# DeltaNet's chunks in two lanes of two heads, each with its own scratch; z kept in the branch's output tile; a plan that separates latency from issue time

**Profiler page.** How to read it: one execution, slowest core, us unless ns; L and a number is a source line. 1 busy time by engine, 2 the same in 40 slices (tenths; PEclk the granted TensorE clock), 3 DMA queues, 4 the chain that set the end, 5 groups by cost and what they waited for, 6 DMA issues and landing times.

```text
span 3097.3 us, 56481 instructions; the slowest of 8 cores (3074.0 to 3097.3 us)
## 1 busy us (share of the span) xinstructions
PE 2539.5 (82%) x18696; PEld 1240.5 (40%) x18960; DVE 1659.1 (54%) x2583; ACT 1710.5 (55%) x2561; POOL 619.1 (20%) x781
## 2 busy tenths in 40 slices
PE   2878797688889784999977788966987988759997
PEld 0334444444435341444433344444433444324443
DVE  3777723636554443555567775064465444445555
ACT  3755543268888885222355555333888888822223
POOL 1544421210010101111035443122000100012110
PEclk7987887589999896999989877956998998879999
DMA  5963563041022002665498543703211200056644
GB/s 136 106 66 36 52 101 84 2 67 18 11 28 23 15 10 59 85 87 72 104 159 81 56 50 40 158 2 57 23 16 17 26 13 15 13 95 91 72 71 163
DMA packets 391117, 184.39 MB, mean 60 GB/s; under 512 B 334016, under 2 KB 352704, under 8 KB 390848
## 3 DMA queue, kind: packets, MB, share of 16 engines
q0 software_dynamic: 327600, 82.50, 29.5%
q1 hardware_dynamic: 63248, 98.27, 10.1%
HBM read 220.22 MB, written 42.34 MB: 85 GB/s over the span
## 4 chain that ended last, share of the span: by engine, by line
PE 61%; issue 11%; DVE 10%; ACT 9%; DMA 5%; POOL 3%; DVEq 0%; POOLq 0%; ACTq 0%; another core or an unknown queue 0%; SPq 0%
PE ps L2534 19%; PE ps L2735 6%; PE ps L2544 6%; PE ps L2556 4%; PE ps L2577 4%; PE ps L2582 3%; PE ps L2744 3%; PE ps L2564 3%; PE ps L2591 2%; DVE s_dacc L2016 2%; PE ps L2350 2%; ACT s_wv L1878 2%; ACT s_pe L1899 1%; PE ps L2433 1%; DMA s_wb<-w_in 1%
## 5 line engine op out<-in xcount | busy, mean ns | idle before, releaser
L2534 PE MATMUL ps<-s_hT,s_wb 128*128 128x512 bf16 x2610 | 638.9, 383 | 16.2 <-POOLq L1568 9.3
L2534 PEld LDWEIGHTS ps<-s_hT,s_wb 128*128 128x128 bf16 x2688 | 255.8, 99 | 327.5 <-issue 44.8
L1646 POOL DMA_DIRECT2D s_wb<-w_in x254 | 226.7, 895 | 747.4 <-PE ps L2534 221.8
L1955 ACT ACTIVATE s_sg<-ps,s_bgh 128x512 f32<-128x512 f32 x192 | 131.9, 687 | 429.3 <-PE ps L2534 429.3
L2156 DVE TENSOR_TENSOR s_run<-s_run,s_spb 128x1024 bf16<-128x1024 bf16 (+3 forms) x288 | 173.8, 604 | 316.1 <-PE ps L2582 214.5
L1864 ACT ACTIVATE s_ez<-ps 128x1024 f32<-128x1024 f32 (+2 forms) x320 | 285.5, 892 | 97.8 <-PE ps L2568 53.0
L1878 ACT ACTIVATE s_wv<-ps 128x1024 bf16<-128x1024 f32 (+2 forms) x320 | 284.3, 895 | 58.0 <-PE ps L2582 52.9
L1871 ACT ACTIVATE s_spb<-s_ez 128x1024 bf16<-128x1024 f32 (+2 forms) x320 | 297.2, 929 | 5.7 <-DVE s_run L2156 0.7
L2016 DVE SCALAR_TENSOR_TENSOR s_dacc<-s_dxin,s_dncw,s_dacc 128x512 f32<-128x512 f32 x288 | 257.2, 904 | 59.1 <-ACT s_dacc L1774 47.1
L2350 PE MATMUL ps<-s_hT,s_wb 128*128 128x512 bf16 x992 | 247.9, 398 | 35.7 <-DMA s_wb<-w_in 22.2
L2544 PE MATMUL ps<-s_hT,s_wb 128*128 128x512 bf16 x984 | 247.7, 404 | 15.3 <-DVE s_dPTm L2093 7.3
(11 more groups left out here) (258 smaller groups left out, 3849.8 us busy)
## 6 DMA issues: line engine op xcount, KB each, us to landing
s_wb<-w_in POOLq DMA_DIRECT2D x252, 256.0 KB, 5.4
gs<-s_fst SPq DMA_DIRECT2D x64, 256.0 KB, 3.5
s_kg<-gs SPq DMA_DIRECT2D x64, 256.0 KB, 7.2
s_xt<-xT SPq DMA_DIRECT2D x4, 2048.0 KB, 10.7
s_oRT<-xT SPq DMA_DIRECT2D x4, 2048.0 KB, 10.1
zs<-s_fst SPq DMA_DIRECT2D x64, 128.0 KB, 2.7
s_fst<-zs SPq DMA_DIRECT2D x64, 128.0 KB, 2.3
s_wout<-w_out POOLq DMA_DIRECT2D x16, 256.0 KB, 9.4
```

The costliest lines, as they stand in the source:

```text
L1646: pool.dma_start(out=wbp[w["slot"]][:, 0:w["rows"], 0:n], in_=wsrc[nm][l, :, c0:c0 + n].rearrange("(k p) n -> p k n", p=128)).then_inc(SE( ...
L2534: i = pe.matmul(ps[b][:, :], lhsT=wb(w)[:, k, :], rhs=hT[:, k, tsl(u)], start=(k == 0), stop=(k == 7))
```

**Starting point.**

- median of 3 runs: 3100.46 us (3097.03 to 3233.05)
- the profiled execution's own time: 3099.18 us
- span of the slowest core in it: 3097.3 us (all cores 3074.0 to 3097.3)
- mean granted TensorE clock: 0.874 on that core, 0.880 and 0.879 by die
- PE busy: 2539.5 us (82%)
- ACT, DVE, POOL busy: 1710.5 us (55%), 1659.1 us (54%), 619.1 us (20%)
- DeltaNet's part matrices (`s_dPTm`) on the engines: 168 to 2104 us, in two stretches, one per layer
- chain that ended last: PE 61%, issue 11%, DVE 10%, ACT 9%, DMA 5%, POOL 3%

**Task.**

```python
qkv = silu(causal_depthwise_conv(concat([dn_q, dn_k, dn_v]), dn_conv_w[l]))
cq, ck, cv = split(qkv, 3)                        # cq, ck are l2-normalised per head
g_log = -exp(dn_a_log[l]) * softplus(dn_a + dn_dt_bias[l]);  beta = sigmoid(dn_b)
...
gc = cumsum(g)                                     # within a chunk of 64
decay = exp(where(tril, gc[..., :, None] - gc[..., None, :], -inf))
lower = where(strict, (k_beta @ k.T) * decay, 0.0)
t_inv = triangular_solve(eye + lower, eye)         # per head and chunk
u = t_inv @ v_beta
w = t_inv @ (k_beta * exp(gc)[..., None])
a_intra = where(tril, (q @ k.T) * decay, 0.0)
def step(state, xs):                               # 32 chunks, one after the other
    v_new = u_c - w_c @ state
    o = (q_c * exp(g_c)[..., None]) @ state + a_c @ v_new
    state = state * exp(g_last) + (k_c * exp(g_last - g_c)[..., None]).T @ v_new
...
o_dn = merge_heads(rmsnorm(o_dn, dn_norm_g[l])) * silu(dn_z)
```

**Patch.**

`chunk_part` becomes two lanes, one for each pair of heads, with their own `rk`, `gj`, `rb`, `bg`, `ed`, `dd`, `Pm`, `PTm`, `Tt`, `kbg` and `vb`. The tiles `gb`, `gb2` and `egcb` stay shared: the front of a part, which uses them, is taken by one lane at a time (`D["front"]`). The exponentials for q move to a lane of their own, `eg_lane`, and the products of the front ask for 1 or 2 free banks where they asked for 3. `LT` is written over `dd`. Silu(z) is written into `obT`, which the norm's last product then overwrites, so the two `zsT` buffers and the wait of z for the norms of block bt - 2 go. The plan's clocks change: an estimate on ACT or DVE occupies its engine for 0.09 or 0.07 us less, and a PE result is seen 0.24 us after its end instead of 0.15; some PE estimates in other stages are smaller. The matmuls and the other instructions stay the same in number and size. Below, the diff is cut to its core; the tile names that only gain an index are left out.

```diff
-        self.clk[eng] = s + us
+        self.clk[eng] = s + us - {"act": 0.09, "dve": 0.07}.get(eng, 0.0)
         if out:
-            self.at[out] = s + us + (0.15 if eng == "pe" else 0.06)
+            self.at[out] = s + us + (0.24 if eng == "pe" else 0.07)
...
-        weave(P, [scan_part(D), chunk_part(D), norm_lane(D), ksq_lane(D), silu_lane(D), cp_lane(D), tap_lane(D), z_lane(D), mm_lane(D), fill_ev_lane(D), fill_lane(D)])
+                 scratch={}, out_free={}, hist={}, S=None, q_conv=[], q_z=[], eg=[], fp={}, front=0, cps=[], taps=[], ks=[], norms=[])
+        weave(P, [scan_part(D), chunk_part(D, 0), chunk_part(D, 1), eg_lane(D), norm_lane(D), ksq_lane(D), silu_lane(D), cp_lane(D), tap_lane(D), z_lane(D), mm_lane(D), fill_ev_lane(D), fill_lane(D)])
...
-            while bt >= 2 and (bt - 2, 3) not in D["zr"]:
-                yield lambda: (bt - 2, 3) in D["zr"]
-            yield ("act", [u["p"]["mm"], D["zr"].get((bt - 2, 3))], 0, "silu")
+            yield ("act", [u["p"]["mm"]], 0, "silu")
             D["q_z"].pop(0)
-            z = P.unit("d_z", l=l, h=h, bt=bt, p=u["p"], free=D["zr"].get((bt - 2, 3)))
+            z = P.unit("d_z", l=l, h=h, bt=bt, p=u["p"])
             D["z"][bt, h] = z["z"] = read(u["p"])
-            P.est("act", 0.59, [u["p"]["mm"], z["free"]], z["z"], "silu")
+            P.est("act", 0.59, [u["p"]["mm"]], z["z"], "silu")
...
-    def chunk_part(D):
+    def chunk_part(D, g):
         l = D["l"]
+        hs = (2 * g, 2 * g + 1)
+        V = {}
...
-                while not all((bt, h) in D["q"] for h in hs) or (bt >= 2 and bt - 2 not in D["out_free"]):
-                    yield lambda: not (not all((bt, h) in D["q"] for h in hs) or (bt >= 2 and bt - 2 not in D["out_free"]))
-                A = dict(l=l, bt=bt, g=g, hs=hs, par=bt % 2, prev=D["scratch"], out_free=D["out_free"].get(bt - 2, []))
-                D["scratch"] = A
-                V = A["prev"]
-                kw = dict(A=A)
-                e1p = V["e1"]["mm"] if V else None
-                yield ("dve", [e1p], 3)
-                P.unit("c_gb", **kw)
-                A["gb"] = dv()
-                P.est("dve", 0.69, [e1p], A["gb"])
-                yield ("pe", [A["gb"]], 3)
-                P.unit("c_gm", **kw)
-                A["gcb"], A["e0"], A["e1"] = product(), product(), product()
-                P.est("pe", 1.25, [A["gb"], A["gcb"]["free"]], A["gcb"]["mm"])
-                P.est("pe", 1.0, [A["e0"]["free"]], A["e0"]["mm"])
-                P.est("pe", 1.0, [A["e1"]["free"]], A["e1"]["mm"])
...
-                yield ("pe", [*A["k_in"], A["gb2"]], 3)
-                A["nb"] = product()
-                P.unit("c_nb", **kw)
-                P.est("pe", 1.0, [A["gb2"], A["nb"]["free"]], A["nb"]["mm"])
-                A["kk"], A["kq"] = product(), product()
-                P.unit("c_kk", **kw)
-                P.est("pe", 0.5, [*A["k_in"], A["kk"]["free"]], A["kk"]["mm"])
-                P.est("pe", 0.5, [A["kq"]["free"]], A["kq"]["mm"])
...
+            while not all((bt, h) in D["q"] for h in hs) or (bt >= 2 and bt - 2 not in D["out_free"]) or D["front"]:
+                yield lambda: all((bt, h) in D["q"] for h in hs) and (bt < 2 or bt - 2 in D["out_free"]) and not D["front"]
+            A = dict(l=l, bt=bt, g=g, hs=hs, par=bt % 2, prev=V, fp=D["fp"], out_free=D["out_free"].get(bt - 2, []))
+            D["fp"], D["front"] = A, 2
+            kw = dict(A=A)
+            A["q_in"] = [D["q"][bt, h] for h in hs]
+            A["out_wait"] = A["out_free"]
+            e1p = A["fp"]["e1"]["mm"] if A["fp"] else None
+            yield ("dve", [e1p], 0)
+            P.unit("c_gb", **kw)
+            A["gb"] = dv()
+            P.est("dve", 0.69, [e1p], A["gb"])
+            yield ("pe", [A["gb"]], 1)
+            A["gcb"] = product()
+            P.unit("c_gm", **kw)
+            P.est("pe", 0.85, [A["gb"], A["gcb"]["free"]], A["gcb"]["mm"])
+            D["eg"].append(A)
...
+            A["k_in"] = [D["k"][bt, h] for h in hs]
+            yield ("pe", [*A["k_in"]], 2)
+            A["kq"], A["kk"] = product(), product()
+            P.unit("c_kk", **kw)
+            P.est("pe", 0.45, [*A["k_in"], A["kq"]["free"]], A["kq"]["mm"])
+            P.est("pe", 0.45, [A["kk"]["free"]], A["kk"]["mm"])
+            yield ("dve", [A["kq"]["mm"], A["dd"]], 0)
+            A["aT"] = read(A["kq"])
+            P.unit("c_at", **kw)
+            P.est("dve", 0.69, [A["kq"]["mm"], A["dd"]], A["aT"])
+            yield ("dve", [A["kk"]["mm"], A["aT"]], 0)
+            A["LT"] = read(A["kk"])
+            P.unit("c_lt", **kw)
+            P.est("dve", 0.69, [A["kk"]["mm"], A["aT"]], A["LT"])
+            yield ("pe", [A["gb2"]], 1)
+            A["nb"] = product()
+            P.unit("c_nb", **kw)
+            P.est("pe", 0.53, [A["gb2"], A["nb"]["free"]], A["nb"]["mm"])
+            D["front"] -= 1
+            yield ("dve", [A["nb"]["mm"], A["LT"]], 0)
+            A["Pm"] = read(A["nb"])
+            A["T"] = dv()
+            P.unit("c_pm", **kw)
+            P.est("dve", 0.69, [A["nb"]["mm"], A["LT"]], A["Pm"])
+            P.est("dve", 0.69, [A["Pm"]], A["T"])
+            yield ("pe", [A["Pm"]], 1)
+            A["pt"] = product()
+            P.unit("c_pt", **kw)
+            P.est("pe", 0.5, [A["Pm"], A["pt"]["free"]], A["pt"]["mm"])
+            yield ("act", [A["pt"]["mm"]], 0)
+            A["PTm"] = read(A["pt"])
+            P.unit("c_pc", **kw)
+            P.est("act", 0.6, [A["pt"]["mm"]], A["PTm"])
+            L0 = dict(Pm=A["Pm"], PTm=A["PTm"], T=A["T"], tb=0)
+            for lev in range(1, 6):
+                L = dict(lev=lev, prev=L0, A=A, tb=1 - L0["tb"])
+                yield ("pe", [L0["Pm"], L0["PTm"]], 2 if lev < 5 else 1)
...
+            while "qg" not in A:
+                yield lambda: "qg" in A
+            D["out"][bt, g] = V = A
+            for h in hs:
+                D["qkv_free"][bt, h] = [A["qg"][1], A["qsq"], A["kq"]["mm"], A["kp"]["mm"], A["vp"]["mm"], A["gj"]]
+
+    def eg_lane(D):
+        for n in range(8):
+            while len(D["eg"]) <= n:
+                yield lambda: len(D["eg"]) > n
+            A = D["eg"][n]
+            F = A["fp"]
+            A["eg"] = []
+            for s in range(2):
+                e = "e" + "01"[s]
+                yield ("pe", [A["gb"]], 1)
+                A[e] = product()
+                P.unit("c_ge", A=A, s=s)
+                P.est("pe", 0.53, [A[e]["free"]], A[e]["mm"])
+                yield ("act", [A[e]["mm"], F["qg"][1] if F else None], 0, "exp")
+                A["eg"].append(read(A[e]))
+                P.unit("c_eg", A=A, s=s)
+                P.est("act", 0.59, [A[e]["mm"]], A["eg"][s], "exp")
+            yield ("pool", [A["eg"][1], *A["out_free"]], 0)
+            A["qg"] = [po(), po()]
+            P.unit("c_qg", A=A)
+            P.est("pool", 2.5, [A["eg"][0]], A["qg"][1])
+            D["front"] -= 1
+            yield ("act", [*A["q_in"], *A["out_free"]], 0)
+            A["qsq"] = ac()
+            P.unit("c_qs", A=A)
+            P.est("act", 1.06, [*A["q_in"], *A["out_free"]], A["qsq"])
...
-            D["zr"][N["bt"], 3] = N["ob"]
...
-            zsT = [sb(f"dzs{i}", [128, 4, TC], BF16, ph) for i in range(2)]
...
-            rk, gj, rb, bg, ed = [sb("d" + n, [128, 2, 4], F32, ph) for n in ("rk", "gj", "rb", "bg", "ed")]
+            rk, gj, rb, bg, ed = [[sb(f"d{n}{i}", [128, 2, 4], F32, ph) for i in range(2)] for n in ("rk", "gj", "rb", "bg", "ed")]
             gb = sb("dgb", [128, 8, 64], F32, ph)
             gb2 = sb("dgb2", [128, 8, 64], F32, ph)
-            dd = sb("ddd", [128, 8, 64], F32, ph)
-            LT = sb("dLT", [128, 8, 64], F32, ph)
+            dd = [sb(f"ddd{i}", [128, 8, 64], F32, ph) for i in range(2)]
             egcb = [sb(f"degcb{i}", [128, 8, 64], F32, ph) for i in range(2)]
-            Pm = sb("dPm", [128, 8, 64], BF16, ph)
-            PTm = sb("dPTm", [128, 8, 64], BF16, ph)
-            Tt = [sb(f"dTt{i}", [128, 8, 64], BF16, ph) for i in range(2)]
-            kbg = sb("dkbg", [128, 8, 128], BF16, ph)
-            vb = sb("dvb", [128, 8, 128], BF16, ph)
+            Pm = [sb(f"dPm{i}", [128, 8, 64], BF16, ph) for i in range(2)]
+            PTm = [sb(f"dPTm{i}", [128, 8, 64], BF16, ph) for i in range(2)]
+            Tt = [[sb(f"dTt{i}{j}", [128, 8, 64], BF16, ph) for j in range(2)] for i in range(2)]
+            kbg = [sb(f"dkbg{i}", [128, 8, 128], BF16, ph) for i in range(2)]
+            vb = [sb(f"dvb{i}", [128, 8, 128], BF16, ph) for i in range(2)]
...
-                pool.tensor_tensor(out=obT[:, :, ot], in0=ntmp[:, :, :], in1=zsT[N["par"]][:, :, t],
+                pool.tensor_tensor(out=obT[:, :, ot], in0=ntmp[:, :, :], in1=obT[:, :, ot],
...
-                act.activation(out=zsT[u["bt"] % 2][:, u["h"], :], in_=ps[u["p"]["b"]][:, :],
+                act.activation(out=obT[:, u["h"], u["bt"] * TC:(u["bt"] + 1) * TC], in_=ps[u["p"]["b"]][:, :],
...
```

(198 more changed lines are left out.)

159 lines of the change are left out of this document (18 added, 141 removed).

**Forecast.** It took one chain of short steps, poorly covered by fill matmuls, to bound the DeltaNet stage. PE at 90% busy saves 72 us a layer, plus a few for the clock: 3100 - 150 = 2950 us, range 2875 to 3035 us.

**After the run.** The kernel now needs 5.4% less time.

| | kernel before | changed kernel |
|---|---|---|
| the profiled execution's own time | 3099.18 us | 2928.22 us |
| median of 4 runs | 3102.16 us (3097.03 to 3233.05) | 3057.27 us (2928.22 to 3152.31) |
| ratio, 95% interval | | 0.9458 (0.9418 to 0.9498) |
| DeltaNet stage, layer 0 and layer 1 | 550.9 and 554.7 us | 467.9 and 471.3 us |
| stage with the stick-breaking branch, layer 0 and 1 | 609.5 and 608.2 us | 609.6 and 601.4 us |

Three of the four runs of the changed kernel behind its median fell in the chip's slower state, in which one die or both are granted a lower clock; the ratio leaves such runs out, and by it the kernel takes about 0.9458 x 3100 = 2932 us.

A forecast was written before the change was run, and what follows sets the result against it.

The forecast's parts named there:

- No engine is full; the chain of short steps and its cover by the fill jobs bound the stage: DeltaNet stage, 560 us a layer: PE idles some 121 us; 8 serial chunk parts and the scan, badly covered by fill matmuls.
- The plan's charge for a change of table lets the fills pass the exponentials, and the tail then runs bare at a low clock: DeltaNet stage: an exponential waits 81.7 us; from 480 to 640 us PE idles 52.6 us, at clocks 0.71 and 0.57.
- Fills and parts should mix more evenly: DeltaNet stage: two independent chains of squarings, fewer banks for the front and freed convolutions spread the fill work; no separate size.
- PE gets to 90% busy, 438.8 / 0.9 = 488 us, 72 us less per layer and a few for the clock: DeltaNet stage: 438.8 us of PE work at 90% busy takes 488 us; a shorter bare tail may add a few us.
- The total of 150 us: Saving taken for the DeltaNet stages of both layers together, bringing the kernel from 3100 to 2950 us.
- z no longer holds up the convolutions, and the front needs fewer free banks: DeltaNet stage: two parts of the change expected to help fills and parts mix more evenly; no separate size.
- The rest of the kernel hardly changes: Outside the DeltaNet stage, which runs from about 80 to 640 us in a layer, little was expected to change.
- The two risks: DeltaNet stage: exponentials still starved, 3020 us; or starved a block earlier, with a bare tail of two blocks, 3110 us.
- the 3020 us named for starved exponentials: Kernel time if the table charge still starves exponentials: only the last block's two parts overlap, about 40 us a layer.

**Why the prediction was right in size, and which steps missed.**

The main cause: in the kernel before, the DeltaNet stage ran its parts one after the other, and its plan parked the chain: it held it still for 81.7 us in one layer and 82.6 us in the other while, in layer 0, 47 of the 64 fill jobs ran alone. That left the last three parts and the scan bare for 135 us, with PE busy for 82.6 of them at a granted clock of 0.58. The change mends both faults, and most of the gain comes with either: the kernel before with nothing but new constants in the plan, which end the parking, took 2946.65 and 2960.22 us. With both faults put back into the changed kernel it took 3061.44 us; with the parking alone put back 2991.76 us; with only the parts one at a time again 2952.86 us; with neither 2928.22 us. The two largely mend the same idle time of PE, so they do not add: coming from 0.9895 of the time before, taking away the parking alone is worth 3.7 points, two lanes alone 2.2, both 4.4.

- "No engine is full; the chain of short steps and its cover by the fill jobs bound the stage": right. On core 7, which has every matmul on record in both profiles, PE's idle time in layer 0's stage fell from 113.0 to 63.7 us, and that is most of the 84 us saved there. The Trainium skill, "Perfetto Trace Analysis", section "Identifying the Most-Contended Engine", warns that the busy share of matmuls does not measure how close a kernel is to its limit, because they are pipelined. This trace shows the overlap: 368 fill matmuls, 379 ns each, took 79.59 us in a row, 216 ns apiece.
- "The plan's charge for a change of table lets the fills pass the exponentials, and the tail then runs bare at a low clock": right, and shown. The kernel before with the charge lowered from 1.3 to 1.0 us, and nothing else, took 2988.29 us (ratio 0.9617). The charge itself was of the right size: the load took 1.28 us, and the exponential began 1.29 us after the load's start. The Trainium skill, "ScalarE: Activation LUTs", section "What ACT_TABLE_LOAD costs", states 1283 ns for the load and with a drain some 2.66 us for the switch; the first agrees, the second is not seen here. One reading in this step was off: the part that waited was not one of the last block but the second pair's of the third block, so this part and both of the last block ran bare.
- "Fills and parts should mix more evenly": wrong. With two lanes, 18 of the 64 fill jobs ran before the last norm, against 17 before the parking in the old order, and 46 then ran alone for 79.6 us, against 47 for 81.3 us. What brought the gain instead is that the stage outside the bare fill jobs shrank from 472 to 389 us on core 7, and that the fills came after the chain and no longer in its middle. The even mix is what the same kernel did with one part at a time, where only 22.2 us of fills stood alone; it took 2952.86 us. Such a mix with two lanes was not tried.
- "PE gets to 90% busy, 438.8 / 0.9 = 488 us, 72 us less per layer and a few for the clock": near in the sum, by luck in part. PE came to (325.96 + 79.59) / 467 = 87%, and the saving was 83.0 and 83.4 us a layer. Two terms missed in opposite directions. The idle time was to fall by 72 us a layer and fell by 49 on core 7. PE's busy time was to shrink by a few us through the clock and shrank by 35, from 440.1 to 405.3 us, as the granted clock of the stage rose from 0.80 to 0.93; how much of this is the clock and how much is matmuls that follow each other more closely was not separated. The total of 150 us was measured as about 168.
- "z no longer holds up the convolutions, and the front needs fewer free banks": no gain of their own is shown. In layer 0 the projections for q, k, v and z ended at 351 us instead of 417, but at 393 us with the plan's new constants alone. With one part at a time and everything else of the change the kernel took 2952.86 us, no less than the 2946.65 and 2960.22 us of the old parts with the new constants.
- "The rest of the kernel hardly changes": right for the sum. The next stage took 609.5 us before and 609.6 us after in layer 0, although some estimates of the plan for it were changed, and 608.2 and 601.4 us in layer 1.
- The two risks did not come. The exponentials were not starved at two lanes, even with the plan's old constants (2935.72 us). With the third block's exponential held back by force until the last fill job, the kernel took 2991.76 us and not the 3020 us named for starved exponentials.

**What to carry to other kernels.**

When a plan orders work greedily by who could start first, look for a long stretch in which one kind of filler runs alone and everything else waits on a step that could have run: a charge of 1.3 us against a rival that comes every 1.7 us kept an exponential back for 82 us and cost over 3% of the kernel. Try the constants of such a plan on the old kernel before crediting a restructuring with its gain: here they alone brought over 80% of it. Filler that stands alone takes its own time wherever it stands (46 jobs, 79.6 us), but when it is spent ahead of a chain, the chain then runs bare and at a lower clock; and two remedies for one idle time do not add.

**What was not expected of the hardware.**

- The bare tail pays twice. In each of the three kernels with it (135, 115 and 133 us long) PE was busy for 61, 69 and 64% of it and the granted clock was 0.58, 0.62 and 0.57; in the parts of the changed kernel from 400 to 480 us, busy for 85%, it was 0.98. The median squaring matmul took 237 ns against 193.
- The clock does not follow the busy share of such a stretch alone: from 160 to 240 us the changed kernel was granted 0.75 with PE busy for 65.19 us, and from 240 to 320 us 0.93 with 66.23 us:

```profile
160.00:240.00 80.00, 65.19 (x865) 35.72 (x864) 61.77 (x87) 41.33 (x71) 30.45 (x39) 0.75 0.41 38
240.00:320.00 80.00, 66.23 (x884) 34.56 (x883) 76.12 (x103) 52.77 (x85) 44.58 (x63) 0.93 0.59 54
```

What made the clock of these two stretches differ was not tried.
